# Closing layer norm of a two-layer trunk: 640 tokens in one pass, or two halves of 320 with square root and reciprocal

**Trace summary.** How to read it: one execution, slowest core, us unless ns; L and a number is a source line. 1 busy time by engine, 2 the same in 40 slices (tenths; PEclk the granted TensorE clock), 3 DMA queues, 4 the chain that set the end, 5 groups by cost and what they waited for, 6 DMA issues and landing times. The chain is left out here.

```text
span 2907.6 us, 48276 instructions
## 1 busy us (share of the span) xinstructions
PE 2472.5 (85%) x20678; PEld 2027.4 (70%) x20679; DVE 958.7 (33%) x1681; ACT 719.1 (25%) x1152; POOL 297.3 (10%) x458
## 2 busy tenths in 40 slices
PE   5999678997699999979995798857794999889981
PEld 4555468887599999945554787846793444889981
DVE  1623243543522222227323565421111000222125
ACT  1141241223422122131513323231111000222124
POOL 3300011110300000100000121111001000111003
PEclk8999888997899999989998898868897999999996
DMA  8122035581123123201220000215572232999872
GB/s 212 51 58 58 19 96 142 138 214 37 51 75 99 53 74 95 64 15 51 58 61 9 6 3 2 59 42 153 151 227 61 80 89 64 258 260 257 237 210 112
DMA packets 535314, 290.91 MB, mean 100 GB/s; under 512 B 22226, under 2 KB 528436, under 8 KB 535091
## 3 DMA queue, kind: packets, MB, share of 16 engines
q1 hardware_dynamic: 519280, 265.32, 33.8%
q0 software_dynamic: 15520, 22.11, 2.3%
q10 hardware_dynamic: 291, 0.10, 0.0%
HBM read 289.56 MB, written 29.36 MB: 110 GB/s over the span
## 5 line engine op out<-in xcount | busy, mean ns | idle before, releaser
L2436 PE MATMUL psum<-h_after,ring 128*128 128x128 f32 (+3 forms) x2816 | 481.8, 335 | 7.0 <-DVE h_after L2595 7.0
L2436 PEld LDWEIGHTS psum<-h_after,ring 128*128 128x128 f32 x2816 | 395.9, 195 | 93.4 <-issue 83.7
L688 PE MATMUL psum<-h_after,ring 128*128 128x512 f32 (+1 forms) x832 | 229.3, 438 | 15.4 <-PEq L515 15.4
L2452 PE MATMUL psum<-u_closing,ring 128*128 128x128 f32 (+3 forms) x1408 | 236.6, 330 | 0.0
L688 PE MATMUL psum<-h_first,ring 128*128 128x512 f32 (+1 forms) x832 | 228.1, 437 | 5.0 <-PEq L515 5.0
L2452 PEld LDWEIGHTS psum<-u_closing,ring 128*128 128x128 f32 x1408 | 193.6, 191 | 42.1 <-issue 41.9
L688 PEld LDWEIGHTS psum<-h_after,ring 128*128 128x128 f32 x832 | 127.3, 193 | 117.1 <-issue 116.6
L2601 DVE TENSOR_TENSOR u_closing<-work_closing,psum 128x640 f32<-128x640 f32 x88 | 72.3, 821 | 402.1 <-PE psum L2436 402.1
L688 PEld LDWEIGHTS psum<-h_first,ring 128*128 128x128 f32 x832 | 126.7, 192 | 106.0 <-issue 105.5
L1845 PE MATMUL psum<-ffn_trunk_high,ffn_weights_high 128*128 128x320 f32 x704 | 162.4, 312 | 17.2 <-DVE ffn_trunk_low L2220 17.1
L1845 PE MATMUL psum<-ffn_trunk_low,ffn_weights_high 128*128 128x320 f32 x704 | 161.2, 310 | 0.0
(11 more groups left out here) (568 smaller groups left out, 3792.8 us busy)
## 6 DMA issues: line engine op xcount, KB each, us to landing
ring<-in_w_ada_dram SPq DMA_DIRECT2D x96, 512.0 KB, 7.1
ring<-in_moe_w_gate_dram SPq DMA_DIRECT2D x88, 512.0 KB, 4.8
ring<-in_moe_w_up_dram SPq DMA_DIRECT2D x88, 512.0 KB, 5.0
ring<-in_moe_w_down_dram SPq DMA_DIRECT2D x64, 704.0 KB, 7.0
ring<-in_w_in_dram SPq DMA_DIRECT2D x52, 512.0 KB, 3.8
ring<-in_ffn_w_gate_dram SPq DMA_DIRECT2D x22, 512.0 KB, 3.9
ring<-in_ffn_w_up_dram SPq DMA_DIRECT2D x22, 512.0 KB, 3.8
ring<-in_ffn_w_down_dram SPq DMA_DIRECT2D x16, 704.0 KB, 4.5
```

The costliest lines, as they stand in the source:

```text
L688: ins = nc.tensor.matmul(psum[0:m, n % 4, c0:c1], w[:, k, :], h[:, k, c0:c1], start=(k == 0), stop=(k == KD - 1))
L2436: ins = nc.tensor.matmul(psum[:, i % 4, c0:c1], w[:, k, :], h[:, k, c0:c1], start=(k == 0), stop=(k == KD - 1))
L2452: ins = nc.tensor.matmul(psum[:, m % 4, c0:c1], w[:, k, :], hidden[k][:, c0:c1], start=(k == 0), stop=(k == FT - 1))
```

**Starting point.**

- time, median of 3 runs: 2909.59 us (2906.22 to 2912.68)
- time of the profiled execution: 2909.43 us
- span of the profiled execution: 2907.6 us
- TensorE (PE) busy: 2472.5 us, 85%
- VectorE (DVE) busy: 958.7 us, 33%
- ScalarE (ACT) busy: 719.1 us, 25%
- GpSimd (POOL) busy: 297.3 us, 10%
- closings, first mean product to last affine: 747.50 to 772.25, 1251.90 to 1276.65, 1884.62 to 1911.02 us

**Computes.**

```python
def _layer_norm(x, g, b):
    xf = x.astype(jnp.float32)
    xc = xf - jnp.mean(xf, -1, keepdims=True)
    var = jnp.mean(xc * xc, -1, keepdims=True)
    return (xc * lax.rsqrt(var + EPS)).astype(x.dtype) * g + b

def _layer(x, mod, p, ffn, s0_gla, s0_gdn, latent):
    ...
    x = _layer_norm(ALPHA * x + g1 * m, p['ln1_g'], p['ln1_b'])
    f = ffn(x * (1 + sc2) + sh2)
    x = _layer_norm(ALPHA * x + g2 * f, p['ln2_g'], p['ln2_b'])
    return x, st_gla, st_gdn
```

**Change tried.**

`close` works on two slices of 320 tokens. The mean and the sum of squares of each half have a PSUM region of their own. The inverse root is a square root on ScalarE followed by a reciprocal on VectorE. The first half's root stands in ScalarE's program between the fourth and the fifth square of the second half, the second half's root after the last square, and all the affines after that. The number of products stays at 18 (with 320 columns each in place of 512 and 128), subtracts, squares, scalings and affines double to 16 each with half the columns.

```diff
@@ -1777,53 +1777,59 @@
         def close(l, name, ln_g, ln_b):
-            vector_done, scalar_done, tensor_done = (sem(f"{name}_{n}", l) for n in ("vector", "scalar", "products"))
+            centered, squared, summed_up, mean, root, inverse, scaled = \
+                (sem(f"close_{n}", l) for n in ("centered", "squared", "squares_summed", "mean", "root", "inverse", "scaled"))
             sq = [u[:, k, 0:T] for k in range(KD)]
-            rs = tmp[:, 0, :]
+            rs, std = tmp[:, 0, :], tmp[:, 1, :]
+            sides = [slice(0, T // 2), slice(T // 2, T)]
             with nc.Block() as block:
                 @block.tensor
                 def _(pe):
-                    for c0, c1 in SHORT:
-                        ins = nc.tensor.matmul(psum[:, 0, c0:c1], mean_d[:], x_sum[:, c0:c1], start=True, stop=True)
-                    ins.then_inc(tensor_done.sem, tensor_done.up())
-                    for k in range(KD):
-                        pe.wait_ge(scalar_done.sem, scalar_done.at(k + 1))
-                        for c0, c1 in SHORT:
-                            ins = nc.tensor.matmul(psum[:, 1, c0:c1], mean_d[:], sq[k][:, c0:c1],
+                    for i, c in enumerate(sides):
+                        nc.tensor.matmul(psum[:, i, 0:T // 2], mean_d[:], x_sum[:, c], start=True, stop=True)\
+                            .then_inc(mean.sem, mean.up())
+                    for i, c in enumerate(sides):
+                        for k in range(KD):
+                            pe.wait_ge(squared.sem, squared.at(i * KD + k + 1))
+                            ins = nc.tensor.matmul(psum[:, 2 + i, 0:T // 2], mean_d[:], sq[k][:, c],
                                                    start=(k == 0), stop=(k == KD - 1))
-                    ins.then_inc(tensor_done.sem, tensor_done.up())
+                        ins.then_inc(summed_up.sem, summed_up.up())
                 @block.vector
                 def _(dve):
-                    dve.wait_ge(tensor_done.sem, tensor_done.at(1))
-                    for k in range(KD):
-                        nc.vector.tensor_tensor(x[:, k, :], x[:, k, :], psum[:, 0, 0:T], ALU.subtract)\
-                            .then_inc(vector_done.sem, vector_done.up())
-                    dve.wait_ge(scalar_done.sem, scalar_done.at(KD + 2))
-                    dve.wait_ge(vector_done.sem, vector_done.n)
-                    for k in range(KD):
-                        nc.vector.tensor_tensor(x[:, k, :], x[:, k, :], rs, ALU.mult)\
-                            .then_inc(vector_done.sem, vector_done.up())
+                    for i, c in enumerate(sides):
+                        dve.wait_ge(mean.sem, mean.at(i + 1))
+                        for k in range(KD):
+                            nc.vector.tensor_tensor(x[:, k, c], x[:, k, c], psum[:, i, 0:T // 2], ALU.subtract)\
+                                .then_inc(centered.sem, centered.up())
+                    for i, c in enumerate(sides):
+                        dve.wait_ge(root.sem, root.at(i + 1))
+                        nc.vector.reciprocal(rs[:, c], std[:, c]).then_inc(inverse.sem, inverse.up())
+                        dve.wait_ge(inverse.sem, inverse.at(i + 1))
+                        dve.wait_ge(squared.sem, squared.at((i + 1) * KD))
+                        for k in range(KD):
+                            nc.vector.tensor_tensor(x[:, k, c], x[:, k, c], rs[:, c], ALU.mult)\
+                                .then_inc(scaled.sem, scaled.up())
                 @block.scalar
                 def _(act):
-                    for k in range(KD):
-                        act.wait_ge(vector_done.sem, vector_done.at(k + 1))
-                        nc.scalar.activation(sq[k], x[:, k, :], ACT.Square).then_inc(scalar_done.sem, scalar_done.up())
-                    act.wait_ge(tensor_done.sem, tensor_done.at(2))
-                    nc.scalar.activation(rs, psum[:, 1, 0:T], ACT.Ln, bias=eps_col[:, 0:1])\
-                        .then_inc(scalar_done.sem, scalar_done.up())
-                    act.wait_ge(scalar_done.sem, scalar_done.n)
-                    nc.scalar.activation(rs, rs, ACT.Exp, scale=-0.5).then_inc(scalar_done.sem, scalar_done.up())
-                    for k in range(KD):
-                        act.wait_ge(vector_done.sem, vector_done.at(KD + k + 1))
-                        nc.scalar.activation(x[:, k, :], x[:, k, :], ACT.Identity,
-                                                  scale=pa[:, l, ln_g + k:ln_g + k + 1],
-                                                  bias=pa[:, l, ln_b + k:ln_b + k + 1])\
-                                                      .then_inc(scalar_done.sem, scalar_done.up())
+                    def take_root(i):
+                        act.wait_ge(summed_up.sem, summed_up.at(i + 1))
+                        nc.scalar.activation(std[:, sides[i]], psum[:, 2 + i, 0:T // 2], ACT.Sqrt, bias=eps_col[:, 0:1])\
+                            .then_inc(root.sem, root.up())
+                    for i, c in enumerate(sides):
+                        for k in range(KD):
+                            if i and k == KD // 2:
+                                take_root(0)
+                            act.wait_ge(centered.sem, centered.at(i * KD + k + 1))
+                            nc.scalar.activation(sq[k][:, c], x[:, k, c], ACT.Square).then_inc(squared.sem, squared.up())
+                    take_root(1)
+                    for i, c in enumerate(sides):
+                        for k in range(KD):
+                            act.wait_ge(scaled.sem, scaled.at(i * KD + k + 1))
+                            nc.scalar.activation(x[:, k, c], x[:, k, c], ACT.Identity,
+                                                 scale=pa[:, l, ln_g + k:ln_g + k + 1],
+                                                 bias=pa[:, l, ln_b + k:ln_b + k + 1])
         HALF = T // 2
```

**Effect.** The edit hardly moved the run time (-0.36%).

The changed kernel takes 2898.09 us (median of 19 runs, 2879.96 to 2911.08) against 2908.09 us (19 runs, 2893.86 to 2915.95) for the kernel before: a ratio of 0.9964, 95% interval 0.9947 to 0.9981. That is 10 us faster, by the interval between 5.5 and 15.4 us.

The account below looks back on a forecast made before the run. The kernel is bound mostly by TensorE, but at the change by three serial closings, each falling from 24.7 to about 23.1 us; three give 5 us, hence 2904.5 us, range 2897 to 2912.

Parts of the forecast that it names:

- a shorter serial chain: In each of three closings, which add their time to the end: from 24.7 to about 23.1 us, three giving 5 us.
- the largest term of its gain: In each closing, one mean product for the first half moves the end of the products about 1.2 us earlier.
- The closing is a serial chain that the later stages wait for: All three closings, TensorE nearly idle: each falls from 24.7 to about 23.1 us, and later stages pass on the 5 us.
- The end of the sum of squares, put at 13.1 us: TensorE in each closing: products keep their columns, only start earlier, and end 13.1 us after the closing's start.
- the slow-clock stretch: First TensorE products of a closing: 640 columns took 2.07 us in the mean product, 1.33 on average in the sum.
- Dropping a table load and the exponential against a reciprocal: Inverse root in each closing: one of two table loads and the exponential go; a 320-element reciprocal costs 2.7 us.
- The 4.3 us at which it saw the kernel become slower: Reciprocals of 4.3 us each on VectorE: closing 1.6 us worse than before, 2914 us in all; slower by over 0.2% 0.15.
- What limits the part behind the sum: VectorE's reciprocal (12.1), eight scalings (15.4), second reciprocal (18.1), first scaling (18.5), then ScalarE's last eight affines, ending at 23.1 us.
- The price of an affine, 0.56 us: ScalarE at a closing's end: 0.56 us per affine of 320 columns, 16 of them 9.0 us instead of 6.6.
- the reciprocal of about 1 us: Cheap-reciprocal case on VectorE in the closings: ScalarE becomes the limit and the gain is near 7 us.
- The overlap: In each closing the second half's products run beneath the first half's root (at 9.4 us), reciprocal and scaling.

**Why the prediction was right on the side and short on the size.**

The prediction said 2904.5 us, a gain of 5 us, in a range of 2897 to 2912 us; measured were 2898.09 us, a gain of 10. That lies 1.1 us above the low end of the range. Faster by over 0.2% was forecast at 0.40 and within 0.2% at 0.45, so the outcome was not its likeliest case. The mechanism, a shorter serial chain, was right; the largest term of its gain was about half of what was measured.

The main cause of the measured gain is that TensorE ends the sum of squares earlier in each of the three closings: at 12.0 to 12.8 us after the closing's start instead of 14.4 to 16.0, which is 7.6 of the 10.95 us that the closings lost. With mean, subtract, square and sum in halves and everything behind the sum as before, the kernel took 0.9963 of the time before (0.9942 to 0.9985) and its closings lost 9.0 us. The sums' ends added up over the three closings are 44.8 and 44.6 us in the two kernels of full width without the filled pause, and 37.1 us in the changed kernel, 35.8 with the front alone in halves and 35.9 with two affines moved to VectorE besides.

- **The closing is a serial chain that the later stages wait for.** Right. The closings went from 75.90 to 64.95 us together and the time by 10 us; what the third closing lost, 4.80 us, is what the rest of the span lost from its start on. The prediction took the first closing, 24.7 us, for all three; the third took 26.40 us before and alone gave 4.80 of the 10.95.
- **The end of the sum of squares, put at 13.1 us.** This is the term that was mis-sized. The prediction moved the end by 1.2 us, for the mean product of the first half, and left the slow-clock stretch where the trace before had it. The end moved by 2.5 us on average, and two effects stand in the term's place. The sum starts 1.6 us earlier on average (3.0 to 4.2 us after the closing's start before, 1.9 to 2.5 after). Some 1.0 us of that is the mean product that no longer lies ahead of it, 0.6 is half a subtract and half a square, which the prediction left out: from the first subtract to the sum's start it was 1.64 us before and 1.05 after. And TensorE passes from the mean to the sum with 0.5 us of pause or none instead of 1.7 us, and the granted clock is up sooner: in the second 5 us of the closings it was 0.78, 0.70 and 0.50 of full speed before and 1.00, 0.97 and 0.99 after. Filling that pause in the kernel before with a product that nobody reads brought the same stretches to 1.00 and the three closings from 75.90 to 69.52 us, although the sum began only 0.1 us earlier on average. In the changed kernel with the first subtract held back until both means were done, the pause returned (1.1 us), the clock fell to 0.74, 0.86 and 0.81, and the closings grew from 64.95 to 69.76 us.
- **Dropping a table load and the exponential against a reciprocal.** The prediction set one against the other and priced the reciprocal of 320 elements at 2.7 us, from rows of 3 and 5 elements; it took 2.15. The 4.3 us at which it saw the kernel become slower did not come about. It is still the dearer of the two: in full width, root and reciprocal alone made the kernel slower, 1.0037 of the time before (1.0015 to 1.0058).
- **What limits the part behind the sum.** The prediction named VectorE: reciprocal, scalings, reciprocal, then the last affines. The trace after shows ScalarE, busy without a gap from the second root to the end: 0.4 us of root and 8.81 us for 16 affines. Two affines moved to VectorE took 1.1 us off that part. The price of an affine, 0.56 us, was right (0.55 measured), and so was 9.0 us for all of them instead of 6.6 (8.81 measured). This part went from 10.38 to 9.27 us, 3.3 us over three closings. The prediction had 10.0 us for it (23.1 less 13.1): the same direction, too small, because two reciprocals of 2.7 us stood in its chain. With reciprocals of 2.15 us that chain is 1.1 us shorter and ends at 22.0, while ScalarE's root and 16 affines, from 13.1 on, end at about 22.5. So ScalarE becomes the limit well above the reciprocal of about 1 us for which the prediction had it. The two stay close. In the first closing after the change VectorE's chain would have let the last affine end some 0.4 us sooner than it did (an estimate: the second half's first scaling ends 16.4 us after the closing's start, eight affines of 0.55 us follow, and the closing took 21.32). And in one closing with two affines moved, where the sum ended at 11.7 us, VectorE was the last. Two of the prediction's sums are 0.1 us off, 14.4 less 1.2 (13.2) and 18.5 plus eight affines (23.0); nothing hangs on it.
- **The overlap.** The prediction let the second half's sum run beneath the first half's inverse root and scaling. That pays only with the square root. In halves but with logarithm and exponential, four table loads of 1.28 us stood in ScalarE's order of work, and the three closings took 73.03 us, 2.9 less than before and 6.1 more than with the same two functions in full width behind a front in halves. The Trainium skill, page "ScalarE: Activation LUTs", section "Table sets: the hidden batching unit", has ln followed by exp at one table load, since one set holds both. The traces here disagree: the logarithm and the exponential of each closing have a load of their own, 1283 ns each, in the kernel before and in this one. By that rule the exponential's load would not be in the chain.

What stays open is how the 7.6 us divide between the earlier start and the clock. They are not independent, as the early start is also what takes the pause away; the sums' starts moved by 4.7 us in all and their lengths by 2.9 us, while the filled pause alone gave 6.4 us, nearly all of it in the sums' lengths. The traces with the pause filled and with the first subtract held back are one execution each, of three closings. And the granted clock varied between executions outside the closings as well, which put 10 us between the two profiles ahead of the first closing; single runs therefore decide nothing here.

**What to carry to other kernels.**

Where a serial stage hands a reduction from engine to engine, try it in halves from its first operation on: most of the gain here was the earlier start and the unbroken run of the slowest engine, not the overlap at its end. Before a cost is put in another's place, price both at the size in use: root and reciprocal lost 2.1 us per closing in full width and helped only in halves, where the first reciprocal ran beneath the other half's sum. When matmuls stand behind a pause, read the granted clock of their stretch before and after a change, and do not carry the slow stretch over unchanged.

**What the runs showed of the hardware.**

- A pause of 1.7 us ahead of the sum of squares went with a granted clock of 0.50 to 0.78 in the second 5 us of a closing; with the pause filled it was 1.00 in all three (in the halved kernel 0.74 to 0.86 with a pause of 1.1 us, 0.97 to 1.00 with 0.5 us or none), and the sum of squares took 8.9 to 9.5 us instead of 10.6 to 11.9. The levels behind these means are 1.2 and 2.4 GHz. The Trainium skill, page "TensorE: Matmul & The Clock Gate", section "Part 1: The HAM clock gate (the "warmup" mystery)", says that the clock is set by how busy TensorE has been lately and that the throttled state is the default; the 0.50 to 0.78 with the pause and the 1.00 with it filled agree with the first of the two.
- VectorE's reciprocal in fp32 took 2.15 us for 320 elements and 4.15 us for 640, 6.3 ns for each further element ((4.153 - 2.150) / 320); a multiply of 640 took 0.82 us.
- An affine on ScalarE with scale and bias from SBUF took 0.55 us for 320 columns and 0.83 us for 640 in sequence, so halving the width made the same columns a third dearer (8.81 us against 6.60).
